# Retention outputs of three head pairs: values stationary in two column halves, and the turning back moved to VectorE

## The chip, the cores and the metric

One core of one Trainium2 chip runs the whole program. The metric is device time in microseconds (us). The core has TensorE (matmuls; results land in PSUM, eight banks of 128 partitions by 512 fp32), VectorE, ScalarE, GpSimd and SyncE (which issues the DMAs of the weights). Each engine runs its own list of instructions in order, and waits on counting semaphores for the others. In the rows PE is TensorE's matmuls, PEld its weight loads, DVE is VectorE, ACT ScalarE, POOL GpSimd.

## The reference, cut to what matters

The program is two layers of a first kind (retention and differential attention, then a gated feed-forward) and two of a second kind, on 256 rows of width 1024, all in fp32. The change touches the retention of the first kind: eight heads of width 64, in four pairs. With the decays of both directions folded into one 256x256 mask per head, it computes

```
scores[t, s] = (q_t . k_s) * 64**-0.5 * decay[t, s]
out[t, :]    = sum over s of scores[t, s] * v[s, :]        # 64 columns per head
ret          = rms_norm(out) * silu(gate)                   # per head
x            = x + concat(ret, attention) @ w_out
```

The reference computes it in chunks of 128; the sums are the same.

## The kernel before, in words

Weights stream through a ring of four slabs (four 128x512 tiles each). ScalarE rounds a slab (`split_hi`), VectorE computes the remainder (`split_lo`, written `splits` in the lists), and TensorE multiplies each tile three times with 512 moving columns. `slab_product` and `half_product` are these products. All the attention work is small, and is written by hand between the products: on TensorE as the steps of the generator `side()`, one step after each slab of four tiles, and, for the last two pairs, between the halves of the first products with `w_out`. Each of the other engines has its own list in the same order of work. No planner is involved.

Two PSUM banks, `turn`, serve in alternation for everything that is turned or summed for attention. A group is opened by TensorE with a wait that the group two before it has been read out (semaphore `turn_free`; it counts two more than the groups read), and its completion raises `turned`. So the reader of group n releases group n+2. Two more banks, `score`, hold the scores.

Pair j (heads 2j and 2j+1) goes like this. `ret_pair(j)` transposes its queries and keys, ScalarE copies them out (`take_pair`). `ret_scores(h)` computes scores with keys on the rows, s by t. VectorE's `retain` multiplies them with the decay into `ret_p` and frees the score bank. `ret_values(j)` (line 719) uses the 128x128 blocks of `ret_p` as stationary operand and 64 columns of values as the moving one: two heads, two row tiles r, two key tiles st, so eight fp32 matmuls, and the result stands with t on the partitions, 128 columns for each r. ScalarE's `take_outputs` copies it to `mixed1` (128x256, line 1228). After two pairs `square_outputs` on ScalarE squares the half, VectorE forms the means, GpSimd takes the roots and multiplies with the gate (`gate_half`), VectorE scales (`ret_half`), and TensorE transposes that half of `mixed1` (`turn_mixed`), which ScalarE and VectorE split into two parts again (`mixed_hi`, `mixed_lo`, line 1685). The attention half of `mixed1` is scaled and turned in the same way before.

The order on TensorE around the change, layer 0 and layer 1 alike, is: last step of the attention's values, `ret_values(0)`, `ret_scores(2)`, `(3)`, `ret_pair(2)`; one slab; a wait for VectorE's scaling of the attention half; `turn_mixed(2)`, `ret_values(1)`, `ret_scores(4)`, `(5)`, `turn_mixed(3)`, `ret_pair(3)`; a half product of 12 matmuls (L558 to L560); `ret_values(2)`, `ret_scores(6)`, `(7)`, a wait for `ret_half(0)`, `turn_mixed(0)`; a half product; `ret_values(3)`; two half products; a wait for `ret_half(1)`, `turn_mixed(1)`; and so on into the feed-forward.

VectorE's list beside it is: `retain((0, 1))`, a split, the means of the attention half (L1846, then L1704), `retain((2, 3))` (L1838), the scaling of the attention half (L1852), a split (L1658), `mixed_lo(0)`, `retain((4, 5))`, the means of the first half, `mixed_lo(2)`, `ret_half(0)` (L1852), a split, `retain((6, 7))`, `mixed_lo(4)`, a split, the means of the second half, `ret_half(1)`, a split, `mixed_lo(6)`.

`pair_values` of the second kind (line 901) already does values the other way: stationary values of 64 columns, two heads in the two column halves of the array, the scores moving. Its results are turned back by TensorE.

Of the kernel before, what the change touches and what calls it, by code (L numbers as in the profile page):

```python
# [28 lines left out]
P = 128  # L29
SEQ = 256  # L30
R = SEQ // P
# [11 lines left out]
RETW, HD = 512, 64  # L43
RH = RETW // HD
DH, DVD = 4, 128
PROJ1 = 4 * RETW + 3 * 512
RQ, RK, RV, RG, DQ, DK, DV = (i * 512 for i in range(7))
FF1 = 2816
PAIRS1 = -(-FF1 // 512)
QUADS, QUAD = 4, 32  # L50
HALF = NB // 2

PROJ2 = 2468
# [141 lines left out]
def build(nc, t, out):  # L195
    with ExitStack() as ctx:
# [45 lines left out]
        proj1 = over("proj1", [P, R, PROJ1], 0)  # L242
# [3 lines left out]
        ret_p = over("ret_p", [P, 2, R * SEQ], 40)  # L246
# [4 lines left out]
        mixed1 = over("mixed1", [P, R, D], 60)  # L251
# [60 lines left out]
        acc, turn, score = [bank[0:2], bank[2:4]], bank[4:6], bank[6:8]  # L312
# [21 lines left out]
        turned = sem("turned")  # L334
        turn_hi = sem("turn_hi")
        turn_free = sem("turn_free")
        scores = sem("scores")
        scores_out = sem("scores_out")
# [169 lines left out]
        def _(pe):  # L508
            q = Place(pe)
# [156 lines left out]
            for l in q.layers(dict(slab=len(KTS1), blk=BLOCKS1, turn=TURNS1, scores=16, dve=9, hid1=PAIRS1)):  # L666
                projection = [q.now("blk") + n for n in range(len(COLS1) + 1)]
                group, item = {}, {}
# [39 lines left out]
                def ret_values(j):  # L708

                    if j == 0:  # L710
                        read_out(projection[6])
                    pe.wait_ge(turn_free, q.next("turn"))
                    o = turn[(q.index("turn") - 1) % 2]
                    for e in range(2):
                        h = 2 * j + e
                        pe.wait_ge(scores_out, item[h] + 2)
                        for r in range(R):
                            for st in range(R):
                                mm = pe.matmul(o[:, r * P + e * HD:r * P + (e + 1) * HD],  # L719
                                               ret_p[:, e, st * SEQ + r * P:st * SEQ + (r + 1) * P],  # L720
                                               proj1[:, st, RV + h * HD:RV + (h + 1) * HD],
                                               start=st == 0, stop=st == R - 1)
                    mm.then_inc(turned, 1)
# [111 lines left out]
            for l in q.layers(dict(slab=len(KTS2), blk=BLOCKS2, turn=TURNS2, scores=12, pool=2, dve=6, hid=UPS,  # L835
# [171 lines left out]
                for name in PRODUCTS:  # L1007
# [6 lines left out]
                    else:  # L1014
# [4 lines left out]
                        at = OUT_OF[n // 2]  # L1019
# [65 lines left out]
        def _(act):  # L1085
            q = Place(act)
# [119 lines left out]
            for l in q.layers(per1):  # L1206
# [17 lines left out]
                def take(dst, src):  # L1224

                    b = next_turn()
                    act.wait_ge(turn_free, q.now("turn") + 1)
                    act.copy(dst, src(b)).then_inc(turn_free, 1)

                def take_outputs(at):  # L1230
                    take(mixed1[:, :, at:at + P], lambda b: b[:, 0:R * P].rearrange("p (r c) -> p r c", r=R))

                def take_pair(j, gain=None):
# [406 lines left out]
        def _(dve):  # L1640
            q = Place(dve)
# [26 lines left out]
            def next_turn():  # L1668
                dve.wait_ge(turned, q.next("turn"))
                return turn[(q.index("turn") - 1) % 2]  # L1670
# [76 lines left out]
            b = next_turn()  # L1747
# [44 lines left out]
            for l in q.layers(dict(slab=len(KTS1), used=len(KTS1), blk=BLOCKS1, turn=TURNS1,  # L1792
# [4 lines left out]
                def splits(n):  # L1797
                    for _ in range(n):
                        split_lo(next(ahead))
# [31 lines left out]
                def retain(heads):  # L1831

                    for h in heads:
                        dve.wait_ge(scores, q.next("scores"))
                        dve.wait_ge(decay_ready, q.next("decay"))
                        for st in range(R):
                            cols = slice(st * SEQ, (st + 1) * SEQ)
                            ins = dve.scalar_tensor_tensor(ret_p[:, h % 2, cols], score[h % 2][:, cols], HD ** -0.5,  # L1838
                                                           decay[h][:, (1 - st) * P:(1 - st) * P + SEQ], ALU.mult, ALU.mult)
                        ins.then_inc(scores_out, 1)  # L1840

                def means(at, src, heads, d):

                    dve.wait_ge(squares, q.next("squares"))
                    n = R * heads
                    step(dve.tensor_reduce(stat[:, at:at + n], src.rearrange("p r (h d) -> p r h d", d=d),  # L1846
                                           AX.X, ALU.add))
                    mean(stat[:, at:at + n], stat[:, at:at + n], d)

                def over_rms(dst, src, at, heads, d):  # L1850
# [3 lines left out]
                                                per_head(at, r, heads, d), ALU.mult)  # L1854
                    return ins

                def ret_half(c):

                    root()
                    dve.wait_ge(gated, q.next("gated"))  # L1860
                    over_rms(mixed1[:, :, c * HALF:(c + 1) * HALF], proj1[:, :, RG + c * HALF:RG + (c + 1) * HALF],
                             S_OR + 8 * c, 4, HD).then_inc(dve_ready, 1)
# [36 lines left out]
                for h in range(DH + 1):  # L1899
# [4 lines left out]
                    if h % 2:  # L1904
                        others(2)
                    splits(1)
                q.next("turn", 2 * DH + 2 + 1 + 1)
                others(2)
                retain((0, 1))
                splits(1)  # L1910
                means(S_P, sqo[:, :, :], DH, DVD)
                retain((2, 3))
                root()
# [2 lines left out]
                splits(1)  # L1916
                mixed_lo(0, G_D)
                others(2)
                q.next("turn")
                retain((4, 5))  # L1920
                means(S_O, sqo[:, :, 0:HALF], 4, HD)
                mixed_lo(2, G_D)
                q.next("turn", 2)
                ret_half(0)
                splits(1)
                retain((6, 7))
                mixed_lo(4, G_R)
                splits(1)
# [514 lines left out]
```

## Time and profile before

| | |
|---|---|
| median of 3 runs | 1428.94 us (1428.54 to 1429.54) |
| the profiled execution's own time | 1429.0 us |
| its span, first to last instruction | 1427.2 us |
| TensorE busy | 1416.0 us, 99% |
| VectorE busy | 1016.9 us, 71% |
| ScalarE busy | 748.0 us, 52% |
| GpSimd busy | 101.1 us, 7% |
| granted TensorE clock, mean share of full speed | 0.998 |

Busy time counts an instruction from its start to its end. Matmuls overlap in the pipeline and their ends are modelled, so a busy TensorE need not be at its peak; the time from one start to the next tells what a matmul costs. In the chain of waits each piece of time is given to the instruction that ran or, where an engine waited, to the one that released it.

### The profile page before, as it was taken

To read this page: it belongs to the slowest core of one execution; us is meant where nothing else is said; L and a number is where in the kernel's file an instruction comes from. 1 tells how busy PE (TensorE), PEld (TensorE's weight loads), DVE (VectorE), ACT (ScalarE), POOL (GpSimd) and SP (SyncE) were. 2 spreads that over 40 slices of the span, in tenths; PEclk is the share of its full clock that TensorE was granted. 3 is DMA by queue.
4 is the path that set the end of the run, shared out by engine and by line. 5 is a ranking of instruction groups with operands and counts; after the bars stand their busy time and mean duration, and the time that the engine had idled before them with its cause. 6 is when DMAs were issued, how large, how long until landed. Compare 5 with 4: busy or idle time off the path is not lost.

```text
span 1427.2 us, 19002 instructions
## 1 busy us (share of the span) xinstructions
PE 1416.0 (99%) x6929; PEld 1177.4 (82%) x6929; DVE 1016.9 (71%) x1349; ACT 748.0 (52%) x988; POOL 101.1 (7%) x117
## 2 busy tenths in 40 slices
PE   9999999999999999999999999999999999999997
PEld 7788888888788888888888888888888888888886
DVE  6766788846756798747799878754467998787542
ACT  6665544445855444446665455544366655555431
POOL 1211000002111000000210000000002200000001
PEclk9999999999999999999999999999999999999999
DMA  9533765565435655556455656555554545665550
GB/s 338 177 118 119 236 194 190 190 190 159 148 109 166 218 184 186 205 160 196 145 173 177 206 199 206 186 196 178 176 189 148 177 163 199 205 208 191 188 181 30
DMA packets 172583, 257.12 MB, mean 180 GB/s; under 512 B 8518, under 2 KB 90323, under 8 KB 172384
## 3 DMA queue, kind: packets, MB, share of 16 engines
q1 hardware_dynamic: 169152, 248.84, 52.3%
q10 hardware_dynamic: 3168, 6.73, 1.4%
q8 instruction: 45, 0.74, 0.2%
q0 software_dynamic: 192, 0.59, 0.1%
q14 instruction: 26, 0.21, 0.0%
HBM read 255.08 MB, written 1.05 MB: 179 GB/s over the span
## 4 chain that ended last, share of the span: by engine, by line
PE 95%; POOL 1%; DVE 1%; issue 1%; ACT 1%; DMA 0%; ACTq 0%; POOLq 0%; DVEq 0%
PE bank L529 24%; PE bank L531 23%; PE bank L530 23%; PE bank L1044 8%; PE bank L575 4%; PE bank L1043 4%; PE bank L558 1%; PE bank L560 1%; PE bank L559 1%; PE bank L719 1%; POOL cst L2381 1%; PE bank L901 1%; PE bank L676 1%; PE bank L702 1%; PE bank L1046 1%
## 5 line engine op out<-in xcount | busy, mean ns | idle before, releaser
L1658 DVE TENSOR_TENSOR w_lo<-w_raw,w_hi 128x2048 fp32r<-128x2048 f32 (+1 forms) x246 | 536.3, 2183 | 165.1 <-ACT w_hi L1108 162.0
L1108 ACT CAST w_hi<-w_raw 128x2048 fp32r<-128x2048 f32 (+1 forms) x246 | 446.7, 1824 | 212.5 <-PE bank L531 188.6
L529 PE MATMUL bank<-w_hi,hT 128*128 128x512 f32 (+1 forms) x1056 | 416.5, 394 | 0.0
L531 PE MATMUL bank<-w_hi,hT 128*128 128x512 f32 (+1 forms) x1056 | 410.9, 389 | 0.0
L530 PE MATMUL bank<-w_lo,hT 128*128 128x512 f32 (+1 forms) x1056 | 410.6, 389 | 0.0
L531 PEld LDWEIGHTS bank<-w_hi,hT 128*128 128x128 f32 x1056 | 198.6, 188 | 41.1
L529 PEld LDWEIGHTS bank<-w_hi,hT 128*128 128x128 f32 x1056 | 198.7, 188 | 40.8 <-issue 2.3
L530 PEld LDWEIGHTS bank<-w_lo,hT 128*128 128x128 f32 x1056 | 198.9, 188 | 38.3
L1044 PE MATMUL bank<-hT,w_hi 128*128 128x512 f32 x512 | 178.1, 396 | 0.3
L1043 PE MATMUL bank<-hT,w_lo 128*128 128x256 f32 x448 | 125.1, 279 | 0.0
L2322 POOL TENSOR_TENSOR stat<-stat,cst 128x2 f32<-128x2 f32 (+4 forms) x24 | 44.9, 1870 | 949.5 <-DVE stat L1704 820.8
L1044 PEld LDWEIGHTS bank<-hT,w_hi 128*128 128x128 f32 x512 | 94.3, 188 | 21.2 <-DVE sum L2252 0.9
L529 PE MATMUL bank<-w_hi,hid2T_hi 128*128 128x512 f32 x240 | 93.5, 389 | 0.0
L531 PE MATMUL bank<-w_hi,hid2T_lo 128*128 128x512 f32 x240 | 93.4, 389 | 0.0
L530 PE MATMUL bank<-w_lo,hid2T_hi 128*128 128x512 f32 x240 | 93.4, 389 | 0.0
L1043 PEld LDWEIGHTS bank<-hT,w_lo 128*128 128x128 f32 x448 | 84.4, 188 | 1.3
L1957 DVE STREAM_TRANSPOSE hid1T<-hid 32x256 f32<-32x256 f32 (+1 forms) x192 | 79.5, 414 | 2.6
L529 PE MATMUL bank<-w_hi,hid1T_hi 128*128 128x512 f32 x176 | 68.7, 390 | 0.0
L531 PE MATMUL bank<-w_hi,hid1T_lo 128*128 128x512 f32 x176 | 68.5, 389 | 0.0
L530 PE MATMUL bank<-w_lo,hid1T_hi 128*128 128x512 f32 x176 | 68.5, 389 | 0.0
L1685 DVE SCALAR_TENSOR_TENSOR hT<-bank,gcols,hT 128x256 fp32r<-128x256 f32 (+1 forms) x72 | 32.6, 507 | 37.9 <-ACT hT L1136 34.9
L1362 ACT ACTIVATE gate<-bank,stat 128x256 f32<-128x256 f32 x44 | 18.5, 471 | 75.9 <-PE bank L531 72.0
(270 smaller groups left out, 1591.6 us busy)
## 6 DMA issues: line engine op xcount, KB each, us to landing
w_raw<-in_w_gate SPq DMA_DIRECT2D x108, 512.0 KB, 3.9
w_raw<-in_w_up SPq DMA_DIRECT2D x108, 512.0 KB, 4.4
w_raw<-in_w_down SPq DMA_DIRECT2D x104, 512.0 KB, 4.3
w_raw<-in_w_in SPq DMA_DIRECT2D x86, 512.0 KB, 4.6
w_raw<-in_w_out SPq DMA_DIRECT2D x16, 512.0 KB, 4.2
w_raw<-in_w_branch SPq DMA_DIRECT2D x32, 256.0 KB, 2.9
w_raw<-in_w_o SPq DMA_DIRECT2D x16, 512.0 KB, 4.6
bgate<-in_b_gate ACTq DMA_DIRECT2D x16, 256.0 KB, 3.2
```

The lines of the kernel that those rows point to most:

```text
L529: pe.matmul(o, hi[:, kt, rows_of(r)], w_hi[:, s, j, 0:cols], start=begin, stop=False)
L530: pe.matmul(o, hi[:, kt, rows_of(r)], w_lo[:, s, j, 0:cols], start=False, stop=False)
L531: mm = pe.matmul(o, lo[:, kt, rows_of(r)], w_hi[:, s, j, 0:cols], start=False, stop=end)
L575: tr = pe.transpose(b[0:m, col:col + n], src, ident[0:n, 0:n])
L1043: pe.matmul(o[:, 0:SEQ], lo[:, kt, cols], hT_hi[:, kt, :], start=False, stop=False)
L1044: mm = pe.matmul(o[:, :], hi[:, kt, cols], hT[:, :, kt, :], start=kt == 0, stop=kt == KT - 1)
L1108: act.copy(w_hi[:, s, 0:kts, :], w_raw[:, s, 0:kts, :]).then_inc(hi_ready, 1)
L1362: ins = act.activation(gate1[:, r, :], a[r][:, 0:HALF], ACT.Silu, scale=rstd[r])
L1658: dve.tensor_tensor(w_lo[:, s, 0:kts, :], w_raw[:, s, 0:kts, :], w_hi[:, s, 0:kts, :].bitcast(F32), ALU.subtract).then_inc(lo_ready, 1)
L1685: return dve.scalar_tensor_tensor(lo, src, gain, hi.bitcast(F32), ALU.mult, ALU.subtract)
L1957: ins = dve.transpose(hid1T[there, 0:2 * n, :].rearrange("p k (r t) -> p (k r) t", r=R)[:, :, here], hid1[here, 0:n, :, :, :].rearrange("p ...
L2322: pool.tensor_tensor(dst, src, half[:, 0:n], ALU.pow).then_inc(rstd_ready, 1)
```

## The change

For pairs 0 to 2, `ret_values(j)` now waits for both heads' `ret_p`, and then multiplies with the values as the stationary operand (128 keys by 64 columns of a head; head e in column half e, so the result stands on partitions 64e to 64e+63) and 256 columns of `ret_p` as the moving one: two key tiles by two heads, four fp32 matmuls. The result stands with the head's columns on the partitions and t along the bank, that is, turned. ScalarE's `take_outputs` for these pairs is left out. In its place VectorE has `turn_back(j)`: 16 transposes of 32 partitions each, which read 2x32 elements per partition from the bank and write `mixed1` with t on the partitions again; the last one raises `turn_free`. `turn_back(0)` stands behind `retain((0, 1))` and a split, ahead of the means of the attention half; `turn_back(1)` behind `mixed_lo(0)`, ahead of `retain((4, 5))`; `turn_back(2)` behind `ret_half(0)` and a split, ahead of `retain((6, 7))`. Pair 3 is left as it was. The `q.next("turn")` edits only keep each engine's count of groups.

```diff
--- before.py
+++ after.py
@@ -48,6 +48,7 @@
 FF1 = 2816
 PAIRS1 = -(-FF1 // 512)
 QUADS, QUAD = 4, 32
+TURNED_BACK = 3
 HALF = NB // 2
 
 PROJ2 = 2468
@@ -711,6 +712,15 @@
                         read_out(projection[6])
                     pe.wait_ge(turn_free, q.next("turn"))
                     o = turn[(q.index("turn") - 1) % 2]
+                    if j < TURNED_BACK:
+                        pe.wait_ge(scores_out, item[2 * j + 1] + 2)
+                        for st in range(R):
+                            for e in range(2):
+                                h = 2 * j + e
+                                mm = pe.matmul(o[e * HD:(e + 1) * HD, 0:SEQ], proj1[:, st, RV + h * HD:RV + (h + 1) * HD],
+                                               ret_p[:, e, st * SEQ:(st + 1) * SEQ], start=st == 0, stop=st == R - 1)
+                        mm.then_inc(turned, 1)
+                        return
                     for e in range(2):
                         h = 2 * j + e
                         pe.wait_ge(scores_out, item[h] + 2)
@@ -1228,6 +1238,9 @@
                     act.copy(dst, src(b)).then_inc(turn_free, 1)
 
                 def take_outputs(at):
+                    if at < TURNED_BACK * P:
+                        q.next("turn")
+                        return
                     take(mixed1[:, :, at:at + P], lambda b: b[:, 0:R * P].rearrange("p (r c) -> p r c", r=R))
 
                 def take_pair(j, gain=None):
@@ -1854,6 +1867,19 @@
                                                 per_head(at, r, heads, d), ALU.mult)
                     return ins
 
+                def turn_back(j):
+
+                    b = next_turn()
+                    if j >= TURNED_BACK:
+                        return
+                    for at in range(QUADS * QUADS):
+                        here, there = (slice(k * QUAD, (k + 1) * QUAD) for k in divmod(at, QUADS))
+                        if at == QUADS * QUADS - 1:
+                            dve.wait_ge(turn_free, q.now("turn") + 1)
+                        ins = dve.transpose(mixed1[there, :, j * P + here.start:j * P + here.stop],
+                                            b[here, 0:SEQ].rearrange("p (r t) -> p r t", r=R)[:, :, there])
+                    ins.then_inc(turn_free, 1)
+
                 def ret_half(c):
 
                     root()
@@ -1904,10 +1930,12 @@
                     if h % 2:
                         others(2)
                     splits(1)
-                q.next("turn", 2 * DH + 2 + 1 + 1)
+                q.next("turn", 2 * DH + 2)
                 others(2)
                 retain((0, 1))
                 splits(1)
+                turn_back(0)
+                q.next("turn")
                 means(S_P, sqo[:, :, :], DH, DVD)
                 retain((2, 3))
                 root()
@@ -1916,13 +1944,14 @@
                 splits(1)
                 mixed_lo(0, G_D)
                 others(2)
-                q.next("turn")
+                turn_back(1)
                 retain((4, 5))
                 means(S_O, sqo[:, :, 0:HALF], 4, HD)
                 mixed_lo(2, G_D)
-                q.next("turn", 2)
+                q.next("turn")
                 ret_half(0)
                 splits(1)
+                turn_back(2)
                 retain((6, 7))
                 mixed_lo(4, G_R)
                 splits(1)
```

## Rows read from the trace of the kernel before

**Rows 1.** The page: chain that ended last, shares of the span by engine.

```profile
PE 95%; POOL 1%; DVE 1%; issue 1%; ACT 1%; DMA 0%; ACTq 0%; POOLq 0%; DVEq 0%
```

**Rows 2.** Stretches: length, busy us of PE, PEld, DVE, ACT, POOL; clock, DMA, GB/s.

```profile
97.39:127.08 29.69, 29.69 (x187) 25.33 (x185) 20.19 (x31) 16.78 (x24) 9.14 (x7) 1.00 0.44 131
...
406.55:436.24 29.69, 29.69 (x187) 25.33 (x185) 20.19 (x31) 16.78 (x24) 9.14 (x7) 1.00 0.40 129
```

**Rows 3.** Timeline of TensorE, layer 0: start, length us, engine, line, operation, tiles, count.

```profile
97.39 1.90 PE L719 MATMUL bank<-proj,ret_p 128*128 128x64 f32 x16
99.22 1.14 PE L702 MATMUL bank<-qkT 64*128 64x256 f32 x8
...
106.27 0.60 PE L575 MATMUL bank<-cst,mixed 128*128 128x128 f32 x4
...
109.61 0.66 PE L575 MATMUL bank<-cst,mixed 128*128 128x128 f32 x4
110.10 0.60 PE L575 MATMUL bank<-cst,proj 128*128 128x128 f32 x4
...
113.29 1.89 PE L719 MATMUL bank<-proj,ret_p 128*128 128x64 f32 x16
...
116.18 0.66 PE L575 MATMUL bank<-cst,mixed 128*128 128x128 f32 x4
...
119.44 1.89 PE L719 MATMUL bank<-proj,ret_p 128*128 128x64 f32 x16
121.14 0.48 PE L558 MATMUL bank<-w_hi,hT 128*128 128x512 f32 x1
```

**Rows 4.** Timeline of TensorE: second kind, values stationary on two column halves.

```profile
682.73 0.87 PE L901 MATMUL bank<-softT,p_b 128*64 128x256 f32 x8
683.53 0.55 PE L575 MATMUL bank<-cst,soft 128*128 128x128 f32 x3
```

**Rows 5.** Groups of VectorE by shape: count, busy us and mean ns of one, idle.

```profile
L1957 DVE STREAM_TRANSPOSE hid1T<-hid 32x256 f32<-32x256 f32 x160 | 69.8, 436 | 2.2
L1698 DVE TENSOR_TENSOR x<-x,bank 128x512 f32<-128x512 f32 x24 | 15.4, 682 | 11.7 <-PE bank L560 8.6 <-PE bank L531 3.1
L1957 DVE STREAM_TRANSPOSE hid1T<-hid 32x128 f32<-32x128 f32 x32 | 9.7, 302 | 0.4
L1838 DVE SCALAR_TENSOR_TENSOR ret_p<-bank,decay 128x256 f32<-128x256 f32 x16 | 5.6, 415 | 11.6 <-PE bank L702 11.6
L1658 DVE TENSOR_TENSOR w_lo<-w_raw,w_hi 128x512 fp32r<-128x512 f32 x2 | 1.4, 692 | 0.2 <-DVE stat L2086 0.2
```

**Rows 6.** Timeline of VectorE, layer 0 (idle before it, in brackets).

```profile
99.08 1.22 DVE L1846 TENSOR_REDUCE stat<-sqo 128x8 f32<-128x1024 f32 x1 [4.38 <-ACT sqo L1276]
...
100.42 1.42 DVE L1838 SCALAR_TENSOR_TENSOR ret_p<-bank,proj 128x256 f32<-128x256 f32 x4
102.26 1.56 DVE L1852 TENSOR_TENSOR mixed<-mixed,stat 128x512 f32<-128x512 f32 x2 [0.43 <-POOL stat L2322]
...
111.97 0.75 DVE L1685 SCALAR_TENSOR_TENSOR hT<-bank,gcols,hT 128x512 fp32r<-128x512 f32 x1
115.03 0.76 DVE L1852 TENSOR_TENSOR mixed<-proj,stat 128x256 f32<-128x256 f32 x2 [2.31 <-POOL proj L2351]
...
164.62 2.29 DVE L1658 TENSOR_TENSOR w_lo<-w_raw,w_hi 128x2048 fp32r<-128x2048 f32 x1 [0.92 <-ACT w_hi L1108]
166.83 3.58 DVE L1957 STREAM_TRANSPOSE hid1T<-hid 32x256 f32<-32x256 f32 x8
```

**Rows 7.** Timeline of ScalarE, layer 0.

```profile
108.64 0.37 ACT L1228 COPY mixed<-bank 128x256 f32<-128x256 f32 x1 [0.96 <-PE bank L719]
...
111.75 1.26 ACT L1221 ACTIVATE proj<-bank,stat 128x512 f32<-128x512 f32 x2
```

**Rows 8.** Timeline of GpSimd, layer 0.

```profile
113.65 1.27 POOL L2351 TENSOR_TENSOR proj<-proj,mixed 128x512 f32<-128x512 f32 x1
```

**Rows 9.** Stretch after the last matmul, columns as in rows 2.

```profile
1419.60:1427.20 7.60, 0.00 (x0) 0.00 (x0) 2.22 (x6) 2.48 (x4) 1.45 (x2) 0.70 0.35 138
```

## The prediction

> **What bounds the kernel now.** I read the chain of waits first: the reader is to see that 95% of the chain that ended last is TensorE's own work [rows 1]. Time is therefore gained only by shortening TensorE's work, and lost by whatever makes TensorE wait. The second view is the busy time by stretches, for the stage that the change rewrites, from the first value matmul of pair 0 to the end of the last turning (97.39 to 127.08 us in layer 0, and the same 29.69 us in layer 1): TensorE is busy in all of it, VectorE in 20.19 of 29.69 us, at the full clock, and both layers agree to the hundredth [rows 2]. So I work out one layer and double it. The third view is the timelines of the four engines in that stage [rows 3, 6 to 8], for what each step of TensorE waits for and how much room it has.
>
> **What the change removes on TensorE.** A `ret_values` of before takes 99.22 - 97.39 = 1.83 us to the next start, and 1.70 us where a product follows (121.14 - 119.44) [rows 3]. Eight fp32 matmuls appear as 16 records, so about 0.11 us each. The new form exists in the second kind: four such matmuls, half of them 256 columns wide and half 128, take 683.53 - 682.73 = 0.80 us, the wait at the end included [rows 4]. The new `ret_values` has all four 256 wide. The scores, four pieces 256 wide that use half of the array's rows each, take 1.07 us with their transition (116.18 - 113.29 = 2.89 us holds one old `ret_values` of 1.82 and one such pair of scores) [rows 3]. Between 0.80 and 1.07 I take 0.96. That saves 0.86 us a pair, 2.58 us a layer, 5.2 us in all, if nothing waits.
>
> **What it adds on VectorE.** 48 transposes a layer, 32 partitions by 64 elements. The nearest rows are the transposes of the feed-forward: 436 ns for 256 elements, 302 ns for 128 [rows 5], which is 1.05 ns an element and some 168 ns fixed; 64 elements make 235 ns. They don't overlap: eight of 256 take 3.58 us, so (3.58 - 0.44) / 7 = 0.449 us from start to start, 14 ns more than one lasts [rows 6]. So 249 ns each, and 3.98 us for one `turn_back`. Bounds: upwards the 128-wide row itself, 316 ns, 5.06 us; downwards an operation that does overlap its successor, as the four `retain` operations do (one lasts 0.41 us [rows 5], four take 1.42 us [rows 6], so they start 0.33 us apart, some 83 ns less than one lasts), 152 ns each, 2.43 us. I take 3.98, since it is the same instruction at the next sizes.
>
> The Trainium skill, "VectorE: DVE Perf Modes", section "The TRN2 errata", gives a read from PSUM 62 cycles more than one from SBUF; by it each transpose would take 65 ns more, `turn_back` about 5.0 us, and the sum below would be about +23 us. The trace speaks against the surcharge: 128x512 with one operand in a bank took 682 ns, and 692 ns from SBUF alone [rows 5].
>
> ScalarE loses three copies a layer, 0.37 us each [rows 7]. That is worth nothing by itself: the copy was the quick release of the bank, and its place is taken by work at a fixed point of VectorE's list.
>
> **Capacity.** 20.19 + 3 x 3.98 = 32.1 us of VectorE stand against 29.69 - 2.58 = 27.1 us of stage. VectorE, which was 9.5 us idle, becomes the longer list before any order is looked at.
>
> **Where TensorE waits, step by step (layer 0).** I allow 0.05 us for each signal, 0.3 us a layer in all.
>
> 1. `ret_values(0)` starts at 97.39 as before [rows 3] and its last result is now out at 98.43 (0.96 us, and 0.08 for the last matmul's end). `turn_back(0)` runs to 102.44. The reduction behind it started at 99.08 before [rows 6], since ScalarE's squares were the later; it now starts 3.36 us later, and the scaling of the attention half, which began 3.18 us after the reduction (102.26 - 99.08, the root on GpSimd in between) and takes 1.5 us, ends at 107.12. TensorE comes to that wait at 106.27 - 0.86 = 105.41 [rows 3]: **1.77 us**. Before, this had 2.4 us of room.
> 2. `turn_mixed(2)` (0.44), `ret_values(1)` (0.96) and two scores (1.08) bring TensorE to 109.65, where `turn_mixed(3)` needs the bank of `turn_mixed(2)`. VectorE has first the split that stands behind the scaling (2.3 us [rows 6]) and `mixed_lo(0)` (0.75): 110.17. **0.57 us**.
> 3. `ret_pair(3)`, 0.49 us later (110.10 - 109.61 [rows 3]), needs the bank of `ret_values(1)`. Before, ScalarE freed it at 109.01 [rows 7]. Now `turn_back(1)` begins only when `mixed_lo(0)` is done and ends at 114.15: **3.49 us**. The whole of TensorE stands behind this.
> 4. `ret_pair(3)` and the half product (0.35 + 2.84, from 110.10 to 113.29 [rows 3]) end at 117.4. `ret_values(2)` needs the bank of `turn_mixed(3)`: on ScalarE the squares come behind `turn_back(1)`, then a table load, then `mixed_hi(2)`, and VectorE's `mixed_lo(2)` began 2.96 us after the release (111.97 - 109.01 [rows 6, 7]) and takes 0.75. **0.42 us**.
> 5. Behind it TensorE waits for `ret_half(0)`. ScalarE ends the gate's projection 4.0 us after the release (113.01 - 109.01 [rows 7]); GpSimd's product 1.3 us [rows 8] and VectorE's 0.72 [rows 6] follow: 120.24, TensorE is there 0.43 us sooner. **0.43 us**.
> 6. `turn_mixed(0)` and the half product (3.26, from 116.18 to 119.44 [rows 3]) end at 123.55. The old-form `ret_values(3)` needs `retain((6, 7))`, and VectorE has a split (2.25), `turn_back(2)` (3.98) and the `retain` (1.36) behind `ret_half(0)`: 127.83. **4.33 us**.
>
> Behind that, `ret_half(1)` and the rest hang on `ret_values(3)` by the same steps as before, when TensorE did not wait there (busy in all of the stage [rows 2]); so they move along as a whole. The waits sum to 11.01 us, less 2.58 saved: **+8.4 us a layer, +16.9 us in all**. From the profiled execution's own 1429.0 us (0.1 above the median of the runs) this gives **1445.9 us**. `turn_back` enters the chain three times (steps 1, 3, 6), so each us of its length is 3 us a layer: with 2.43 us the same steps give +3.8 a layer, 1436.6 us; with 5.06, +11.7 and 1452.3 us. The bounds of the new `ret_values` move this by 0.2 us only, as TensorE waits anyway.
>
> **Rivals.**
>
> Short transposes (15%): VectorE overlaps them, 2.43 us a turn: 1436.6 us. For it: other operations overlap [rows 6]. Against: transposes in that trace don't.
>
> The clock falls in the waits (20%). After the last matmul, with none to follow, the clock fell: 0.70 as mean of a stretch of 7.60 us in which no matmul ran is 4.6 us at the lower level, 1.2 GHz, hence a fall some 3.0 us after the end [rows 9]. The waits of steps 3 and 6 are longer than that, and stand between short works. The time at the lower level is not to be seen in rows; if it is as long as the fall took, a fall costs 3.0 / 2 = 1.5 us of lost work, and one to four falls give 1447.4 to 1451.9 us. If it lasted to the next long wait it would be about 8 us a fall. Against: no wait of before is of that length in the stage.
>
> Transposes without a fixed part (7%), so that the change comes out even: 64 elements at 1.05 ns are 67 ns, 1.07 us a turn. Then steps 1 and 2 don't wait, and steps 3 to 6 wait 0.36, 0.42, 0.43 and 1.42, 2.63 against 2.58 saved: 1429.1 us. It decides from 1.05 us a turn downwards. The Trainium skill, "Vector Engine (DVE) Microarchitecture Reference", section 3.8, has the transpose "Pipelined to sustain one element per cycle per lane"; the slope of 1.05 ns agrees, the fixed 168 ns speak against reading it as the whole price [rows 5].
>
> The cover holds (8%): VectorE's list is not what TensorE stands behind, for instance since ScalarE or another reader releases the banks sooner than I read; then the 5.2 us are gained, 1423.8 us. For it: 9.5 us of VectorE are idle in the stage [rows 2]. Against: steps 3 and 6 follow from the order of two lists alone.
>
> **How the numbers follow.** Forecast 50%, the rivals as given. A measurement of this kernel tells 0.2%, 2.9 us, from no change. Faster 8% (the cover holds), no change 7% (no fixed part), slower 85% (the rest). The range goes from just under short transposes, 1435, to above the long ones and falls of the clock together, 1456.
>
> **What would show it.** Right: `ret_values` of pairs 0 to 2 at about 0.96 us from start to next start; 96 transposes from a bank of about 235 ns; TensorE idle ahead of `turn_mixed(2)`, `ret_pair(3)` and `ret_values(3)`, in both layers, the longest, of over 3 us, ahead of the last two, ended by VectorE. Wrong: transposes under 150 ns or over 320; no idle TensorE in the stage; a granted clock under 1.00 there; or waits outside the stage.

## The result, and the profile after

| | before | after |
|---|---|---|
| median of four runs each, us | 1428.86 (1428.54 to 1429.54) | 1452.42 (1449.63 to 1454.14) |
| the profiled execution's own time, us | 1429.0 | 1449.63 |
| its span, us | 1427.2 | 1447.5 |
| mean granted clock in it | 0.998 | 0.993 |

The ratio of the times is 1.0163 (1.0151 to 1.0174): the change costs 23.6 us. The profiled execution is the quickest of the four; the others show a clock of 0.990 to 0.991.

The change did what it says. TensorE's timeline of after, layer 0 (start, length, engine, line, operation, tiles, count, idle before it in brackets), with the stops that were not there before [rows 3]:

```profile
98.29 1.08 PE L720 MATMUL bank<-ret_p,proj 128*64 128x256 f32 x8
99.31 1.14 PE L703 MATMUL bank<-qkT 64*128 64x256 f32 x8
...
108.61 0.66 PE L576 MATMUL bank<-cst,mixed 128*128 128x128 f32 x4 [2.10 <-DVE mixed L1865]
109.20 1.13 PE L720 MATMUL bank<-ret_p,proj 128*64 128x256 f32 x8
110.26 2.08 PE L703 MATMUL bank<-qkT 64*128 64x256 f32 x8
112.27 1.12 PE L576 MATMUL bank<-cst,mixed 128*128 128x128 f32 x4
115.53 0.66 PE L576 MATMUL bank<-cst,proj 128*128 128x128 f32 x4 [2.14 <-DVE mixed L1879]
...
129.00 2.20 PE L729 MATMUL bank<-proj,ret_p 128*128 128x64 f32 x16 [3.04 <-DVE ret_p L1851]
...
137.92 0.60 PE L576 MATMUL bank<-cst,mixed 128*128 128x128 f32 x4
```

`ret_values(0)` takes 99.31 - 98.29 = 1.02 us to the next start, 1.83 before [rows 3]. TensorE then stands 2.10 us before `turn_mixed(2)`, 2.14 before `ret_pair(3)` and 3.04 before `ret_values(3)`. The scores behind the first stop (110.26) last 2.08 us instead of 1.14: the clock. By stretches (length, busy us of PE, PEld, DVE, ACT, POOL; granted clock, DMA share, GB/s), both layers of after:

```profile
109.60:113.00 3.40, 3.40 (x20) 2.07 (x16) 3.32 (x9) 0.48 (x1) 0.00 (x0) 0.58 0.23 43
113.00:117.00 4.00, 1.86 (x11) 1.30 (x10) 3.85 (x15) 1.40 (x2) 0.00 (x0) 0.93 0.64 225
117.00:120.40 3.40, 3.40 (x9) 2.27 (x7) 1.43 (x3) 3.39 (x7) 2.37 (x2) 0.51 0.00 0
120.40:130.60 10.20, 7.16 (x48) 5.39 (x47) 9.31 (x25) 3.93 (x3) 0.55 (x1) 1.00 0.32 104
130.60:134.00 3.40, 3.40 (x11) 2.82 (x11) 2.88 (x3) 1.01 (x2) 2.06 (x2) 0.50 0.11 19
134.00:137.90 3.90, 3.90 (x18) 3.14 (x17) 2.61 (x3) 0.00 (x0) 1.26 (x1) 1.00 0.77 261
...
434.40:441.20 6.80, 6.10 (x16) 4.55 (x16) 4.12 (x12) 6.01 (x8) 2.92 (x2) 0.50 0.10 34
```

Where rows 2 had 1.00 throughout, three pieces of layer 0 and one of layer 1 ran at the lower level, 1.2 GHz (0.50). VectorE's timeline shows what TensorE stood behind, and the groups by shape what one transpose costs:

```profile
99.42 4.14 DVE L1879 STREAM_TRANSPOSE mixed<-bank 32x64 f32<-32x64 f32 x16 [3.90 <-PE bank L720]
103.59 1.22 DVE L1859 TENSOR_REDUCE stat<-sqo 128x8 f32<-128x1024 f32 x1
...
106.77 1.79 DVE L1865 TENSOR_TENSOR mixed<-mixed,stat 128x512 f32<-128x512 f32 x2 [0.30 <-POOL stat L2351]
108.48 2.28 DVE L1671 TENSOR_TENSOR w_lo<-w_raw,w_hi 128x2048 fp32r<-128x2048 f32 x1
110.68 0.74 DVE L1698 SCALAR_TENSOR_TENSOR hT<-bank,gcols,hT 128x512 fp32r<-128x512 f32 x1
111.34 4.12 DVE L1879 STREAM_TRANSPOSE mixed<-bank 32x64 f32<-32x64 f32 x16
```

```profile
L1879 DVE STREAM_TRANSPOSE mixed<-bank 32x64 f32<-32x64 f32 x96 | 23.6, 246 | 9.0 <-PE bank L720 7.8
```

The reduction that began at 99.08 [rows 6] begins at 103.59, behind 4.14 us of transposes. The waits summed over both layers, TensorE's largest (us in total, times, longest):

```profile
PE bank L576 <- DVE mixed L1879: 5.5, 2, 3.4
PE bank L729 <- DVE ret_p L1851: 4.9, 2, 3.0
PE bank L576 <- DVE mixed L1865: 4.2, 2, 2.1
```

For all kernels I read one length from the timelines, the **stage**: from the start of the eight value matmuls (L694) in the step before `ret_values(0)` to the start of `turn_mixed(1)` (137.92). It is 37.85 us in both layers of before (88.87 to 126.72 in layer 0). Between the two stages the time is the same in every kernel, 271.3 to 271.4 us, and behind them it is 991.3 to 991.7 us; what a kernel gains or loses by the change is therefore read from its two differences from 37.85. Ahead of the first stage the profiled executions differ by up to 2.5 us (87.18 us in e2, 88.42 to 89.71 in the others), in work that no experiment touches; with one profile of each kernel, that can't be told from the spread of single executions. So the stages and the medians need not agree to the microsecond.

| kernel | stage, layer 0 / 1, us | median, us | ratio to before (95%) |
|---|---|---|---|
| after | 48.24 / 46.67 | 1452.42 | 1.0163 (1.0151 to 1.0174) |
| e1, one copy for 16 transposes | 36.58 / 36.57 | 1426.97 | 0.9980 (0.9971 to 0.9989) |
| e2, old matmuls, transposes kept | 51.61 / 49.45 | 1454.74 | 1.0181 (1.0166 to 1.0197) |
| e3, waits filled | 46.67 / 46.66 | 1447.50 | 1.0126 (1.0110 to 1.0141) |
| e4, pairs 0 and 1 earlier | 40.14 / 40.15 | 1434.27 | 1.0034 (1.0021 to 1.0048) |
| e5, pair 0 alone | 42.63 / 42.64 | 1439.46 | 1.0073 (1.0058 to 1.0089) |
| e5, pair 1 alone | 41.75 / 42.03 | 1438.08 | 1.0056 (1.0041 to 1.0071) |
| e5, pair 2 alone | 44.00 / 44.66 | 1441.91 | 1.0089 (1.0074 to 1.0105) |
| e6, e4 with the turns cut in two | 38.27 / 38.29 | 1429.99 | 1.0005 (0.9996 to 1.0014) |
| e7, e6 with a split moved | 39.00 / 38.71 | 1430.87 | 1.0010 (1.0001 to 1.0019) |
| e8, pair 0 alone, wait filled | 39.50 / 39.48 | 1432.64 | 1.0022 (1.0013 to 1.0031) |
| e9, pair 0 alone, earlier | 37.46 / 37.44 | 1428.87 | 0.9995 (0.9986 to 1.0004) |

Each ratio is against the kernel before on the same chip (1428.86 to 1429.51 us).

### The profile page after: what moved, and what is told of

Same layout as the page of the kernel before. It is cut to its first block, busy times and chain, and to the rows that moved or that the text cites. A ratio compares the mean times of both kernels' runs of the same rounds, so it can differ in the third digit from the quotient of the medians.

```text
span 1447.5 us, 18992 instructions
## 1 busy us (share of the span) xinstructions
PE 1421.6 (98%) x6881; PEld 1174.3 (81%) x6881; DVE 1040.8 (72%) x1445; ACT 745.9 (52%) x982; POOL 101.2 (7%) x117
## 4 chain that ended last, share of the span: by engine, by line
PE 91%; DVE 4%; POOL 2%; issue 2%; ACT 1%; DMA 0%; ACTq 0%; POOLq 0%; DVEq 0%
PE bank L530 23%; PE bank L532 23%; PE bank L531 23%; PE bank L1054 8%; PE bank L1053 4%; PE bank L576 3%; DVE mixed L1879 1%; POOL cst L2410 1%; PE bank L559 1%; PE bank L561 1%; PE bank L560 1%; PE bank L911 1%; PE bank L677 1%; PE bank L1056 1%; PE bank L694 0%
```

## The experiments

**e1: is it the length of the transposes?** One copy of the same 128x256 takes the place of the 16 transposes; VectorE still releases the bank, at the same place in its list. The values are left unturned.

```diff
-                    for at in range(QUADS * QUADS):
...
+                    dve.tensor_copy(mixed1[:, :, j * P:(j + 1) * P],
+                                    b[:, 0:SEQ].rearrange("p (r t) -> p r t", r=R)).then_inc(turn_free, 1)
```

> The changed kernel with one VectorE copy of 128x256 from the bank in place of the 16 transposes of each turn_back, at the same place of the list (the turning itself is left out). TensorE's new form, the missing ScalarE copies and the order of all lists stay. Theory A (the transposes' length in VectorE's list makes TensorE wait): a turn_back of 0.42 us leaves waits of some 0.1, 0.4 and 0.8 us a layer ahead of ret_values(2), turn_mixed(0) and ret_values(3), and the new form saves 0.8 us a pair, so -1.2 us a layer: about 1426.5 us, clock 1.00 in the stage. Theory B (the new form on TensorE, or the release of the bank by VectorE instead of ScalarE, costs the time whatever VectorE does): 1440 us or more. If the new form saved nothing: about 1431 us.

1426.97 us. The copy takes 0.42 us where the transposes took 4.14:

```profile
98.94 0.42 DVE L1876 COPY mixed<-bank 128x256 f32<-128x256 f32 x1 [3.92 <-PE bank L720]
99.41 1.22 DVE L1859 TENSOR_REDUCE stat<-sqo 128x8 f32<-128x1024 f32 x1
```

What is left of the waits in the stage is 0.5 us before `turn_mixed(0)`, in each layer, and some 0.3 us before `ret_values(2)`. So neither TensorE's new form nor the move of the release to VectorE costs anything to speak of: with a short operation there the new form gains 2 x 1.27 us. The loss is the length of the transposes.

**e2: the transposes without the gain.** TensorE keeps the old matmuls for all pairs; VectorE transposes their results, which need none.

```diff
-                    if j < TURNED_BACK:
+                    if False:
```

> The changed kernel with TensorE's old form for all pairs (scores stationary, 16 records a pair), the 16 VectorE transposes kept as they are (they then turn what needs no turning). Theory A: TensorE waits for VectorE anyway, so the 0.8 us a pair that the old form takes longer are mostly spent in waits that are there already: the waits by the lists give +9.8 us a layer instead of +9.0, so within 2 us of the changed kernel, 1449 to 1455 us with the falls of the clock. If the column halves were the cause: back to about 1429 us.

1454.74 us, as expected. The three long waits stand at the same places, the first as long as in after:

```profile
106.82 0.91 PE L576 MATMUL bank<-cst,mixed 128*128 128x128 f32 x4 [2.08 <-DVE mixed L1865]
115.34 0.66 PE L576 MATMUL bank<-cst,proj 128*128 128x128 f32 x4 [1.28 <-DVE mixed L1879]
128.79 3.64 PE L729 MATMUL bank<-proj,ret_p 128*128 128x64 f32 x16 [3.33 <-DVE ret_p L1851]
```

So the loss needs no column halves. How much of the 4.9 us that the new matmuls save (0.81 us a pair) was lost in waits, e2 does not show cleanly: by the medians it is 2.3 us behind after, by the stages of the profiled executions 6.1 us, and that execution has 27.3 us at half clock in its stages against 17.1 in after's.

**e3: what of it is the clock?** Multiplications of the identity with itself, into a bank that is overwritten, fill the three long waits: 6, 13 and 17 of them.

```diff
+                    busy(6)      # before the wait for VectorE's scaling, ahead of turn_mixed(2)
+                    busy(13)     # ahead of ret_pair(3)
+                    busy(17)     # ahead of ret_values(3)
```

> The changed kernel with matmuls of no use (128x128 fp32, the identity by itself, into a free accumulation bank) put on TensorE ahead of three waits: 6 before turn_mixed(2), 13 before ret_pair(3), 17 before ret_values(3), some 0.22 us each and so shorter than the waits of 1.9, 3.7 and 4.5 us. Theory A with the clock as a second cost: the clock stays at 1.00 in the stage, only the waits are left, 2 x 9.0 us with transposes of 0.26 us from start to start: about 1447 us, and the runs lie closer together than the 4.5 us of the changed kernel. Rival (the clock's falls lie in the waits and cost nothing; something else makes 23.5 us of 18): about 1452 us as before. If the fillers are longer than the waits: over 1453 us.

1447.50 us, at a clock of 1.00 in all of the stage; the four runs lie within 0.6 us, those of after within 4.5. Its timeline is the waits at full clock, with the fillers (L749) in them:

```profile
106.08 1.50 PE L749 MATMUL bank<-cst 128*128 128x128 f32 x12
108.34 0.66 PE L576 MATMUL bank<-cst,mixed 128*128 128x128 f32 x4 [0.77 <-DVE mixed L1874]
...
109.94 1.14 PE L703 MATMUL bank<-qkT 64*128 64x256 f32 x8
111.21 0.66 PE L576 MATMUL bank<-cst,mixed 128*128 128x128 f32 x4
111.70 3.07 PE L749 MATMUL bank<-cst 128*128 128x128 f32 x26
115.26 0.66 PE L576 MATMUL bank<-cst,proj 128*128 128x128 f32 x4 [0.49 <-DVE mixed L1888]
...
118.29 0.39 PE L561 MATMUL bank<-w_hi,hT 128*128 128x512 f32 x1
118.97 1.08 PE L720 MATMUL bank<-ret_p,proj 128*64 128x256 f32 x8 [0.29 <-DVE hT L1707]
119.98 1.14 PE L703 MATMUL bank<-qkT 64*128 64x256 f32 x8
121.61 0.66 PE L576 MATMUL bank<-cst,mixed 128*128 128x128 f32 x4 [0.48 <-DVE mixed L1874]
...
124.87 3.96 PE L749 MATMUL bank<-cst 128*128 128x128 f32 x34
128.73 1.97 PE L729 MATMUL bank<-proj,ret_p 128*128 128x64 f32 x16
```

The fillers' starts are where TensorE would have gone on, so each of the six steps of the prediction can be measured here: 108.34 - 106.08 = 2.26 us, 3.56 (115.26 - 111.70) and 3.86 (128.73 - 124.87) directly, and the small ones from the start to be expected without a stop. The last fillers end just as `ret_values(3)` starts, but they did not hold it up: it starts 0.90 us after VectorE's `retain((6, 7))`, as in after (0.91). Against the kernel before of its own session e3 costs 18.0 us; that is the waits less the gain. What after loses beyond that, 4.9 us between the two medians (5.6 by each one's own before), is the clock. In the profiled run of after it is only 1.6 us: its layer 1 has the same stage as e3 (46.67 and 46.66), although the clock was at half there for 6.8 us. That stretch lies between two waits for VectorE, and the waits behind it shrink by what the slow matmuls took (1.82 us of idle before `ret_values(3)`, against the 3.86 of e3). Only the piece of layer 0 behind the last wait (130.6 to 134.0) is paid. That the slower runs of after have their low stretches in such places is likely, but only the profiled one shows them.

**e4: the turns where VectorE has time.** Pairs 0 and 1 are computed in the middle of the slab products ahead of their old places (pair 0 is 3.6 us sooner, counted from the stage's start), where VectorE has idle time; pair 2 is as before the change.

```diff
-TURNED_BACK = 3
+TURNED_BACK = 2
...
+                    early = [at_half(lambda j=j: ret_values(j)) if n == 6 else None for j in range(2)]
-                    slab_product(a, hT_hi, hT_lo, range(0, 4), NB, True, False)
+                    slab_product(a, hT_hi, hT_lo, range(0, 4), NB, True, False, early[0])
...
-                    slab_product(a, hT_hi, hT_lo, range(4, 8), NB, False, True)
+                    slab_product(a, hT_hi, hT_lo, range(4, 8), NB, False, True, early[1])
```

On VectorE `turn_back(1)` goes ahead of `mixed_lo(0)`, and a split from ahead of `mixed_lo(0)` to behind `mixed_lo(2)`; ScalarE's list keeps the new order of the groups.

> Pairs 0 and 1 in the new form with VectorE's transposes, but ret_values(0) and ret_values(1) are put in the middle of the two slab products of the gate's projection, some 3 us earlier each; turn_back(0) then falls into 4.4 us in which VectorE was idle, turn_back(1) takes the place of a split which moves behind mixed_lo(2), into 2.3 us that were idle; pair 2 stays in the old form with ScalarE's copy. Theory A: no wait of TensorE is left, 0.8 us saved for each of four pairs less 0.2 us for each further interruption of a product: about 1426.5 us, clock 1.00 in the stage. Rival (VectorE's 8.3 us more a layer delay something in any order): TensorE idle before turn_mixed(2), turn_mixed(3) or ret_pair(3), 1429 to 1437 us.

1434.27 us: the expectation failed. All long waits are gone and the clock is 1.00, but 1.12 us came up before `turn_mixed(0)`, beside 0.3 to 0.5 at three more places. The new one was not in my list: GpSimd's gate product took 2.83 us instead of 1.27 [rows 8] while VectorE did the moved split.

**e5: one pair at a time.** `j == 0`, `1` or `2` in place of `j < TURNED_BACK`; the other pairs as before the change.

```diff
-                    if j < TURNED_BACK:
+                    if j == 0:
```

> Only pair 0 in the new form with VectorE's transposes; pairs 1 and 2 as before the change. Theory A (the waits follow from the order of the lists): a wait of 1.9 us ahead of turn_mixed(2), less 0.8 us saved: +1.1 us a layer, about 1431.7 us, clock 1.00, as the one wait of 2 us is short. Rival (each turn_back costs alike, a third of the 18 us of waits): about 1435 us.

> Only pair 1 in the new form with VectorE's transposes. Theory A: waits of 3.4 us ahead of ret_pair(3) (its bank is read out by VectorE behind the split and mixed_lo(0), not by the idle ScalarE) and 0.4 us ahead of ret_values(2), less 0.8: +3.0 us a layer, about 1435.5 us, up to 1439 with a fall of the clock in each layer. Rival (each turn_back costs alike): about 1435 us; so this one is told apart by where TensorE is idle.

> Only pair 2 in the new form with VectorE's transposes. Theory A: waits of 0.4 us ahead of turn_mixed(0) and 4.5 us ahead of ret_values(3), less 0.8: +4.1 us a layer, about 1437.5 us, up to 1441 with a fall of the clock in each layer. Rival (each turn_back costs alike): about 1435 us.

Pair 0: 1439.46 us, not the 1431.7 expected. The wait came as expected, 2.10 us, but behind it the clock was at half for 6.8 us in each layer:

```profile
108.40:115.20 6.80, 6.80 (x33) 5.87 (x32) 3.62 (x7) 3.50 (x6) 0.00 (x0) 0.50 0.47 154
115.20:120.00 4.80, 4.80 (x32) 4.24 (x31) 2.37 (x7) 3.92 (x5) 2.88 (x2) 1.00 0.02 3
422.40:429.20 6.80, 6.80 (x33) 5.87 (x32) 3.72 (x7) 3.69 (x6) 0.00 (x0) 0.50 0.46 154
```

Pair 1: 1438.08 us, as expected, with a wait of 3.10 us before `ret_pair(3)` and the clock at half for 3.4 us in each layer. Pair 2: 1441.91 us, just above what was expected, with 3.71 us before `ret_values(3)` and 6.8 us at half. Each pair alone makes the kernel slower, and the three losses together (10.2 + 8.8 + 12.6 = 31.6 us) are more than after's 23.6. In the profiled execution of after, the waits behind the low stretches take up most of what these cost; that this is the whole difference is not shown.

**e8: pair 0 alone, its wait filled.** The same fillers, six of them, in the pair 0 kernel.

```diff
+                    busy(6)      # before the wait for VectorE's scaling, ahead of turn_mixed(2)
```

> As e5_pair0 (pair 0 alone in the new form, a wait of 2.1 us ahead of turn_mixed(2), a fall of the clock of 6.8 us behind it in each layer, 1439.5 us), with 6 matmuls of no use of 0.22 us each on TensorE ahead of that wait. Theory C (what the waits by the lists leave unexplained, 7.8 us here, is the half clock behind the wait): the clock stays at 1.00, about 1431.7 us. Rival (the fall costs nothing, pair 0's turning holds up more than that wait): 1438 to 1440 us.

1432.64 us, 6.8 less than without. The same stretch is at full clock:

```profile
108.40:115.20 6.80, 6.80 (x48) 5.80 (x47) 5.57 (x9) 4.61 (x8) 1.12 (x1) 1.00 0.48 153
```

6.8 us is what 2 x 6.83 us at half the clock lose (half of each). So two thirds of what pair 0 costs alone is the clock, and a third the wait.

**e6: the turns cut in two.** From e4: `turn_back(1)` is split, 7 transposes while GpSimd makes the roots and 9 behind the scaling; `retain((2, 3))` goes ahead of the means; `ret_values(1)` comes a tile sooner; ScalarE's squares wait for pair 1's bank alone.

```diff
+                turn_back(1, 0, 7)
                 root()
...
-                turn_back(1)
+                turn_back(1, 7)
```

> As e4_early, with what made TensorE wait there moved: retain((2, 3)) ahead of the means of the attention half, ret_values(1) one tile earlier, turn_back(1) in two parts (7 transposes while the root is on GpSimd, 9 behind the scaling), and ScalarE's squares wait for pair 1's bank alone and not for mixed_lo(0) too. Theory A: no wait of over 0.3 us is left, four pairs save 0.8 us each less 0.2 us for each further interruption: about 1427 us, 2.5 us under the kernel before. Rival (new waits of some 0.5 us each come up elsewhere in the lists): 1429 to 1433 us.

1429.99 us, level with before, and not the 1427 expected. One wait is left, 0.89 us before `turn_mixed(0)`. GpSimd's and VectorE's timelines:

```profile
112.37 1.64 POOL L2353 TENSOR_TENSOR stat<-stat,cst 128x8 f32<-128x8 f32 x1 [5.92 <-DVE stat L1716]
113.97 2.44 POOL L2382 TENSOR_TENSOR proj<-proj,mixed 128x512 f32<-128x512 f32 x1
```

```profile
113.01 2.28 DVE L1670 TENSOR_TENSOR w_lo<-w_raw,w_hi 128x2048 fp32r<-128x2048 f32 x1
116.52 0.76 DVE L1864 TENSOR_TENSOR mixed<-proj,stat 128x256 f32<-128x256 f32 x2 [1.23 <-POOL proj L2382]
```

Breaking into a slab product costs 0.2 us each time, as expected: the product's matmuls on the two sides of the break take 0.32 and 0.34 us to the next start, instead of 0.23. Some of the shortfall is also in steps that are longer than before, by 0.1 to 0.3 us, around `turn_mixed(2)` and `turn_mixed(3)`.

**e7: the split moved away from the gate product.** From e6: no split stands between `mixed_lo(2)` and `ret_half(0)` any more; the later ones take its work in turn, and one more stands behind the means of the second half.

```diff
                 mixed_lo(2, G_D)
-                splits(1)
                 q.next("turn")
                 ret_half(0)
...
                 means(S_O + 8, sqo[:, :, HALF:NB], 4, HD)
+                splits(1)
```

> As e6_early_split, but the split that stood behind mixed_lo(2) moves behind ret_half(0), and the one behind mixed_lo(4) keeps its place with one more behind the means of the second half. Theory D (the wait of 0.9 us ahead of turn_mixed(0) in e6_early_split comes from GpSimd's gate product, which takes 2.4 us instead of 1.3 while VectorE's split runs beside it): the product is back at 1.3 us, the wait is gone, the stage falls from 38.29 to about 37.3 us a layer (37.85 before the change), about 1428.2 us, 1 us under the kernel before and at the edge of what can be measured. Rival (the wait comes from the later release of pair 1's bank): the wait stays, 1430 us.

1430.87 us. The gate product is back at 1.27 us and the wait before `turn_mixed(0)` is gone, as the theory of a collision has it. The expected gain did not come, because the second move made the same collision with GpSimd's root, which took 3.61 us instead of 1.64; TensorE now waits 1.51 and 1.22 us before `turn_mixed(1)`:

```profile
114.10 1.27 POOL L2382 TENSOR_TENSOR proj<-proj,mixed 128x512 f32<-128x512 f32 x1
...
124.25 3.61 POOL L2353 TENSOR_TENSOR stat<-stat,cst 128x8 f32<-128x8 f32 x1 [0.23 <-DVE stat L1716]
```

```profile
124.08 2.28 DVE L1670 TENSOR_TENSOR w_lo<-w_raw,w_hi 128x2048 fp32r<-128x2048 f32 x1
```

**e9: only the pair for which there is room.** Pair 0 alone, computed in the slab product ahead as in e4, its turn in VectorE's idle time ahead of the means.

```diff
-TURNED_BACK = 3
+TURNED_BACK = 1
...
-                    slab_product(a, hT_hi, hT_lo, range(0, 4), NB, True, False)
+                    slab_product(a, hT_hi, hT_lo, range(0, 4), NB, True, False,
+                                 at_half(lambda: ret_values(0)) if n == 6 else None)
```

> Pair 0 alone in the new form with VectorE's transposes, ret_values(0) in the middle of the first slab product of the gate's projection, so that turn_back(0) lies in VectorE's idle 4.4 us; pairs 1 to 3 and VectorE's splits as before the change. Theory A: no wait of TensorE, no work of VectorE beside GpSimd's; 0.8 us saved less 0.27 us for the interruption of the product: the stage takes 37.3 us a layer instead of 37.85, clock 1.00, about 1428.3 us (0.08% under the kernel before, about what can be told apart). Rival (the copy of the last attention output, which now waits for turn_back(0), delays the means and TensorE waits ahead of turn_mixed(2)): 38 us or more a layer.

1428.87 us, ratio 0.9995 (0.9986 to 1.0004). The transposes run from 94.56, and the means begin when ScalarE's squares are there, not when the transposes are done:

```profile
94.56 4.13 DVE L1880 STREAM_TRANSPOSE mixed<-bank 32x64 f32<-32x64 f32 x16 [0.29 <-PE bank L720]
100.27 1.22 DVE L1859 TENSOR_REDUCE stat<-sqo 128x8 f32<-128x1024 f32 x1 [1.58 <-ACT sqo L1289]
```

TensorE waits nowhere in the stage, which is 0.40 us shorter in each layer. So of the 0.81 us that a pair saves on TensorE half is given back, 0.2 us of it for breaking into the product. (The expectation had put that break at 0.27 us; the rows show 0.2, and smaller steps beside it.) 0.8 us in all is less than these runs can tell from nothing, so the best version found is level with before.

## Why the prediction was right, and where it was off

**Right: the mechanism.** TensorE's own work was shortened, and TensorE then stood for VectorE, before `turn_mixed(2)`, `ret_pair(3)` and `ret_values(3)`. e1 shows that the length of the transposes is the cause: with 0.42 us in place of 4.14 the waits go and the gain appears. The rival in which the cover holds is out, since VectorE's list does release what TensorE needs.

**Right: the steps.** At full clock (e3, layer 0), from start to start:

| step | wait for | predicted, us | measured, us |
|---|---|---|---|
| 1 | `turn_mixed(2)` | 1.77 | 2.26 |
| 2 | `turn_mixed(3)` | 0.57 | 0.20 |
| 3 | `ret_pair(3)` | 3.49 | 3.56 |
| 4 | `ret_values(2)` | 0.42 | 0.45 |
| 5 | `turn_mixed(0)` | 0.43 | 0.56 |
| 6 | `ret_values(3)` | 4.33 | 3.86 |
| | sum | 11.01 | 10.89 |

That the sum agrees so closely is in part luck: steps 1 and 6 are off by 0.49 and -0.47 us and cancel. Step 1 was longer than forecast by the transposes (0.16 us) and by the scaling, which took 1.79 us where the prediction had put 1.5 (1.56 in rows 6). In step 6 the prediction let `ret_values(3)` wait for the whole of `retain((6, 7))`, 1.36 us; it starts 0.90 us after the `retain` begins, since it needs only its first head's half. Steps 2, 4 and 5 are the start in e3 less the start that the same order has without a stop (111.21 - 109.94 - 1.07; 118.97 - 118.29 - 0.23; 121.61 - 119.98 - 1.07). The stage of e3 is 8.82 us longer than before's, 8.4 forecast; about 0.4 us a layer lies outside the six steps and is not assigned.

**Sizes: the transposes and the matmuls.** A transpose lasts 246 ns, forecast 235, and a `turn_back` 4.14 us, forecast 3.98: about right, and well away from both short rivals (2.43 and 1.07 us). The new `ret_values` takes 1.02 us, forecast 0.96. The Trainium skill, "VectorE: DVE Perf Modes", section "The TRN2 errata", gives a read from PSUM 62 cycles more, 65 ns by the prediction's estimate; these transposes show 11 ns at most above the line through the two sizes of rows 5.

**Off: the clock.** One of the prediction's own signs of being wrong came up, a granted clock under 1.00 in the stage, and of its signs of being right one held only in part: of the two waits that were to be over 3 us, one was in each layer (3.04 us before `ret_values(3)` in layer 0, 3.39 before `ret_pair(3)` in layer 1). At full clock, in e3, both are (3.56 and 3.86 us); in after slow matmuls ahead of a wait shorten it. The forecast, 1445.9 us, left the clock out and stood 1.6 us below the kernel without falls (1447.50). The clock was a rival at 20%, and it came: it accounts for most of the 6.5 us by which the median lies above the forecast. Two things in that rival were wrong. It let the clock fall only in waits of over 3 us, by the 3.0 us that it took to fall after the last matmul [rows 9]; but a wait of 2.1 us was followed by a fall in both layers of the pair 0 kernel, and one of 1.89 us in layer 1 of e2, while the waits of up to 1.5 us in e4, e6, e7 and e8 were not. And it priced a fall at 1.5 us wherever it came: a low stretch of 6.8 us cost 3.4 us in the pair 0 kernel, where work with no wait behind it ran in it, and nothing in layer 1 of after, where the next wait took it up. I carried the first error into the expectation for pair 0, which was 7.8 us too low.

**What I had seen only as capacity.** 32.1 us of VectorE against 27.1 us of stage named the bound, and e1 and e9 agree with it: one pair fits, in a place with idle time ahead of it, three do not. The Trainium skill, "TensorEngine Tiling (Array Packing)", section "PSUM Bottleneck", warns that tiling speeds up TensorE but not the evacuation of PSUM, and would use ScalarE and VectorE for it. e1 agrees with the first half: TensorE's part is shorter, while the copy out of the bank takes 0.42 us, as ScalarE's took 0.37 [rows 7]. The 4.14 us of the turning come on top: 0.81 us of TensorE was bought with 4.14 us of VectorE. Whether a part of the turning done by ScalarE would pay was not tried.

## What to carry to other kernels

An engine that is 71% busy over the whole program can still be the bound in the stage that is changed: compare the list that grows with that stage, and look at who stands behind each place of it. Work that is taken off a matmul engine that never waits is lost if the operation that replaces it stands ahead of a release; the same work pays, or costs nothing, where the list has idle time ahead of it. A new wait on TensorE should be priced twice, once as itself and once with the stretch at half clock that may follow; useless matmuls in the wait separate the two in one run.

## What the runs showed of the hardware

**GpSimd waited for VectorE's splits.** Three GpSimd operations that began while a VectorE split ran (a difference of two operands from SBUF, 2.28 us) ended later by nearly all of what was left of it: 2.83 and 2.44 us for the gate product in e4 and e6 instead of 1.27, 3.61 for the root in e7 instead of 1.64. In e6 113.01 + 2.28 - 113.97 = 1.32 us of the split was left, and the product took 1.17 longer; in e7 2.11 were left, and the root took 1.97 longer. The Trainium skill, "SBUF — State Buffer", section "SBUF: two separate sides", says that a VectorE operation with two inputs from SBUF and a GpSimd operation share a port pair as an exclusive lock, and that the later one is blocked. For a GpSimd operation that came second the rows agree, to 0.15 us. The other way round they do not: in e6 the root (112.37 + 1.64 = 114.01) still ran when the split began at 113.01, and the split took its 2.28 us all the same; so did a split in before that began 2.20 us ahead of a root's end. (GpSimd's spans are rough.) The split's place in the list so matters although VectorE itself has time for it.

**The clock** went to half in or after waits of 1.9 to 3.7 us, for 3.4 or 6.8 us at a time (once, in layer 1 of e2, for 10.2), and stayed at 1.00 where the waits were filled with matmuls of no use (e3, e8). Of the waits of 2.1 us, the two before `turn_mixed(2)` in after were followed by different stretches: in layer 0 the clock fell within 2 us of the wait's end, in layer 1 only in the longer wait behind it (from 434.4). What decides between them is open.
